# Seven products per two blocks in the first feed-forward layer, from its fifth block on

### Which function is being tuned?

```python
h = x * (1.0 + sc2) + sh2
f = jnp.square(jax.nn.relu(h @ w_ff1[l])) @ w_ff2[l]
x = layer_norm(ALPHA * x + gt2 * f, ln2_g[l], ln2_b[l])
...
# then the second layer: in-projection, delta rule, stick-breaking attention, router, mixture of experts
```

### What does the change do?

Blocks 0 to 3 stay. Blocks 4 to 31 are computed two at a time (`j` = 2 to 15). The 8 weight tiles of a block are split in two halves of the inner dimension, the tokens in two halves of 128, and the 2x2 by 2x2 block product is done in seven products (Strassen's scheme in Winograd's form), each of 4 `mm` of 128x128 weights by 128 tokens, in the four quarters of PSUM bank 0. The sums of weights S1 to S4 are made by GpSimd for every pair (two sets of buffers), the sums of tokens T1, T2 and T4 once by VectorE, and T3 in place in `hT`. VectorE folds the products in five steps (`first_layer_out`) and takes relu and square in one instruction, so ScalarE's relu and GpSimd's square go for these blocks. Products of `ff2` for the pair before the last stand between the first four and the last three products, and behind them. A few semaphores are merged for their number (`dnp`, `meta_v`), which is cut from the diff.

```diff
         fTr = arena(0, 16, NT)
-        frl = arena(4096, 4, NT)
+        FIRST = 2
+        WS = [arena(19200 + 2048 * n, 4, 512) for n in range(2)]
+        HS = [gnB[:, n, :].rearrange("p (k t) -> p k t", k=4) for n in range(2)] + [arena(4096, 4, P)]
+        p1f = arena(4608, P)
...
+        def ff1_chunk(c):
+            return AT["ffn"] + (0 if c == 0 else 2 * c - 1)
+
+        def ff1_blocks(j):
+
+            w = ring_at(ff1_chunk(j // 2)).rearrange("p (h k n) -> p h k n", h=2, k=4)
+            return [[w[:, h, :, (2 * (j % 2) + i) * P:(2 * (j % 2) + i + 1) * P] for h in range(2)] for i in range(2)]
+
+        def first_parts(j, n):
+
+            return 2 * (j - FIRST) + n
...
-            affine(1, 2)
+
+            def square(f):
+                pool.wait_ge(S.ff_rl, f + 1)
+                nc.gpsimd.tensor_tensor(fTr[:, f, :], fTr[:, f, :], fTr[:, f, :], ALU.mult).then_inc(S.ff_sq, 1)
+
+            def first_layer_sums(j):
+
+                landed_wait(pool, ff1_chunk(j // 2))
+                if j >= FIRST + 2:
+                    pool.wait_ge(S.f1_p, first_parts(j - 2, 2))
+                (a11, a12), (a21, a22) = ff1_blocks(j)
+                s1, s2, s3, s4 = [WS[j % 2][:, n, :].rearrange("p (k f) -> p k f", k=4) for n in range(4)]
+                sub, add = ALU.subtract, ALU.add
+                nc.gpsimd.tensor_tensor(s3, a11, a21, sub)
+                link(nc.gpsimd.tensor_tensor(s1, a21, a22, add))
+                link(nc.gpsimd.tensor_tensor(s2, s1, a11, sub))
+                nc.gpsimd.tensor_tensor(s4, a12, s2, sub).then_inc(S.f1_w, 1)
+
+            square(0)
+            square(1)
+            first_layer_sums(FIRST)
+            square(2)
+            square(3)
+            first_layer_sums(FIRST + 1)
+            pool.wait_ge(S.in_row1, 16)
+            pool.wait_ge(S.xn_tr, tr_count(2, 1))
+            g1_rows, b1_rows = [rowB[:, 1, n:n + 1, :].broadcast_to([P, T, DM]) for n in range(2)]
+            link(nc.gpsimd.tensor_tensor(X[:, :, :], X[:, :, :], g1_rows, ALU.mult))
+            first_layer_sums(FIRST + 2)
+            nc.gpsimd.tensor_tensor(X[:, :, :], X[:, :, :], b1_rows, ALU.add).then_inc(S.affine, 1)
             pool.wait_ge(S.affine, 2)
             rows(3, 1, S.in_row1)
-
-            for f in range(FT):
-                pool.wait_ge(S.ff_rl, f + 1)
-                if f >= 16:
-                    pool.wait_ge(S.y2_mm, (f - 16) // 2 + 1)
-                nc.gpsimd.tensor_tensor(fTr[:, f % 16, :], frl[:, f % 4, :], frl[:, f % 4, :], ALU.mult)\
-                    .then_inc(S.ff_sq, 1)
+            for j in range(FIRST + 3, FT // 2):
+                first_layer_sums(j)
...
             def ff1(f):
-                c, m = f // 4, f % 4
-                n = AT["ffn"] + (0 if c == 0 else 2 * c - 1)
-                if m == 0:
+                n = AT["ffn"]
+                if f == 0:
                     landed_wait(pe, n)
-                if f >= 4:
-                    pe.wait_ge(S.ff_rl, 1 if f == 4 else f)
                 w = ring_at(n).rearrange("p (k n) -> p k n", k=KD)
                 order = (0, 4, 5, 1, 2, 3, 6, 7) if f == 0 else range(KD)
                 for k in order:
@@ -2494,9 +2530,24 @@
                         pe.wait_ge(S.hT, k + 1)
                     if f == 0 and k >= 4:
                         pe.wait_ge(S.hk, KD + k - 3)
-                    last = mm(psum[:, f if f < 4 else 0, 0:NT], w[:, k, m * P:(m + 1) * P], hT[:, k, META:L2],
+                    last = mm(psum[:, f, 0:NT], w[:, k, f * P:(f + 1) * P], hT[:, k, META:L2],
                               start=(k == order[0]), stop=(k == order[-1]))
-                last.then_inc(S.used if m == 3 else S.ff_mm, 1)
+                last.then_inc(S.used if f == 3 else S.ff_mm, 1)
+
+            def first_product(j, i, frees=False):
+
+                (a11, a12), (_, a22) = ff1_blocks(j)
+                s1, s2, s3, s4 = [WS[j % 2][:, n, :].rearrange("p (k f) -> p k f", k=4) for n in range(4)]
+                t1, t2, t4 = HS
+                lhsT, rhs, at = {1: (a11, hT[:, 0:4, tok(0)], 0), 2: (a12, hT[:, 4:8, tok(0)], 1),
+                                 3: (s4, hT[:, 4:8, tok(1)], 1), 4: (a22, t4, 2), 5: (s1, t1, 0), 6: (s2, t2, 2),
+                                 7: (s3, hT[:, 0:4, tok(1)], 3)}[i]
+                for k in range(4):
+                    last = mm(psum[:, 0, at * P:(at + 1) * P], lhsT[:, k, :], rhs[:, k, :],
+                              start=(k == 0), stop=(k == 3))
+                    if k == 0 and frees:
+                        last.then_inc(S.used, 1)
+                return last
...
-                pe.wait_ge(S.ff_st, j + 1)
+                pe.wait_ge(S.ff_st, j + 2 if j == 0 else j + 3)
...
             for f in range(4):
                 ff1(f)
             gate_rows(1, 40, 4)
-            for c in range(1, 8):
-                whole = c < 5
-                ff1(4 * c)
-                if c == 1:
+            for j in range(FIRST, FT // 2):
+                done = 5 * (j - FIRST)
+                q = j - FIRST
+                whole = q < 8
+                landed_wait(pe, ff1_chunk(j // 2))
+                if j == FIRST:
+                    pe.wait_ge(S.ff_rl, 1)
+                    pe.wait_ge(S.ff_st, 1)
+                else:
+                    pe.wait_ge(S.f1_c, done)
+                first_product(j, 1)
+                first_product(j, 2)
+                pe.wait_ge(S.f1_w, j - FIRST + 1)
+                first_product(j, 6)
+                if j == FIRST:
+                    pe.wait_ge(S.ff_st, 3)
+                first_product(j, 7).then_inc(S.f1_p, 1)
+                if j == FIRST:
                     pe.wait_ge(S.ff_rl, 4)
                     pe.wait_ge(S.gtB, 2)
-                ff2(2 * c - 2, (5, 6, 1))
-                ff1(4 * c + 1)
-                ff2(2 * c - 2, (2, 3, 7, 4) if whole else (2, 3)).then_inc(S.y2_mm, 1)
-                ff1(4 * c + 2)
-                ff2(2 * c - 1, (5, 1))
-                ff1(4 * c + 3)
-                ff2(2 * c - 1, (2, 3)).then_inc(S.used, 1)
-                ff2(2 * c - 1, (6, 7, 4) if whole else (6,)).then_inc(S.y2_mm, 1)
+                ff2(q, (5, 1, 2, 7) if whole else (5, 1, 2))
+                pe.wait_ge(S.f1_c, done + 3)
+                first_product(j, 5)
+                first_product(j, 4)
+                first_product(j, 3, j % 2 == 1).then_inc(S.f1_p, 1)
+                last = ff2(q, (3,))
+                if j % 2:
+                    last.then_inc(S.used, 1)
+                ff2(q, (4, 6) if whole else (6,)).then_inc(S.y2_mm, 1)
             ff2(14, (1, 6, 5, 3, 2))
             ff2(15, (1, 6, 5, 3, 2))
...
-            for f in range(FT):
-                if f % 4 < 3:
-                    act.wait_ge(S.ff_mm, 3 * (f // 4) + f % 4 + 1)
+            for f in range(4):
+                if f < 3:
+                    act.wait_ge(S.ff_mm, f + 1)
                 else:
-                    c = f // 4
-                    act.wait_ge(S.used, AT["ffn"] + (0 if c == 0 else 2 * c - 1) + 1)
-                if f >= 4:
-                    act.wait_ge(S.ff_sq, f - 3)
-                nc.scalar.activation(frl[:, f % 4, :], psum[:, f if f < 4 else 0, 0:NT], ACT.Relu).then_inc(S.ff_rl, 1)
-                if f == 3:
-                    act.wait_ge(S.gt_mm, 2)
-                    nc.scalar.copy(gtB[:, 1, :], psum[:, 4:6, :].rearrange("p a b -> p (a b)")).then_inc(S.gtB, 1)
+                    act.wait_ge(S.used, AT["ffn"] + 1)
+                nc.scalar.activation(fTr[:, f, :], psum[:, f, 0:NT], ACT.Relu).then_inc(S.ff_rl, 1)
+            act.wait_ge(S.gt_mm, 2)
+            nc.scalar.copy(gtB[:, 1, :], psum[:, 4:6, :].rearrange("p a b -> p (a b)")).then_inc(S.gtB, 1)
...
             def token_sums(j):
-                dve.wait_ge(S.ff_sq, 2 * j + 2)
+                if j < FIRST:
+                    dve.wait_ge(S.ff_sq, 2 * j + 2)
                 (a11, a21), (a12, a22) = [[fTr[:, (2 * j + k) % 16, h * P:(h + 1) * P] for h in range(2)] for k in range(2)]
                 S1, S2, S3, S4 = SK[:, j % 2, 0, :], SK[:, j % 2, 1, :], SK3[:, j % 8, :], SK[:, j % 2, 2, :]
                 v.tensor_tensor(S3, a11, a21, ALU.subtract)
@@ -2994,11 +3057,46 @@
                 link(v.tensor_tensor(S2, S1, a11, ALU.subtract))
                 v.tensor_tensor(S4, a12, S2, ALU.subtract).then_inc(S.ff_st, 1)
 
+            def first_layer_out(j):
+
+                done = 5 * (j - FIRST)
+                at = 2 * j % 16 * NT
+                blocks = lambda a, n, step=1: scr[:, a:a + ((n - 1) * step + 1) * P]\
+                    .rearrange("p (n w) -> p n w", w=P)[:, 0:(n - 1) * step + 1:step, :]
+                bank = psum[:, 0, :].rearrange("p (n w) -> p n w", w=P)
+                both = lambda a: a.unsqueeze(1).broadcast_to([P, 2, P])
+
+                def step(ins, n):
+                    ins.then_inc(S.f1_c, 1)
+                    dve.wait_ge(S.f1_c, done + n)
+
```

(60 more changed lines are left out.)

### Where does the old version spend its time?

One profiled execution on the slowest core, in us unless ns is written; L12 is line 12 of the kernel. 1 busy time (PEld: TensorE's weight loads), 2 busy tenths in 40 slices (PEclk: granted clock), 3 DMA queues, 4 the chain that ended last, 5 costly groups with the idle time before them and its releaser, 6 DMA issues.

```text
span 893.4 us, 11955 instructions
## 1 busy us (share of the span) xinstructions
PE 851.8 (95%) x4903; PEld 545.6 (61%) x4903; DVE 365.2 (41%) x847; ACT 178.9 (20%) x365; POOL 87.1 (10%) x85
## 2 busy tenths in 40 slices
PE   6999899999999999999999999999988999999893
PEld 3446767866676774588868888877454334444331
DVE  5735846632233336655174532733255122111004
ACT  3226603100000000322224133431021111011001
POOL 0034241410101110210000000000030000000000
PEclk9999999999999999999999999999999999999898
DMA  9998785733344447022534222222897999999993
GB/s 369 426 422 304 268 346 202 316 154 124 118 169 189 189 188 282 1 94 95 189 102 182 95 95 94 104 95 95 356 390 258 404 361 420 422 421 425 420 413 130
DMA packets 23932, 217.23 MB, mean 243 GB/s; under 512 B 3068, under 2 KB 3348, under 8 KB 9154
## 3 DMA queue, kind: packets, MB, share of 16 engines
q1 hardware_dynamic: 21474, 205.76, 57.9%
q0 software_dynamic: 2400, 10.66, 3.2%
HBM read 215.50 MB, written 2.10 MB: 244 GB/s over the span
## 4 chain that ended last, share of the span: by engine, by line
PE 84%; DVE 5%; DMA 4%; SPq 3%; ACT 1%; issue 1%; DVEq 0%; POOLq 0%; ACTq 0%
PE psum L2497 12%; PE psum L2519 11%; PE psum L523 8%; PE psum L475 6%; PE psum L2278 6%; PE psum L1477 6%; PE psum L806 3%; PE psum L2470 3%; PE psum L2252 3%; PE psum L1532 3%; PE psum L1501 3%; DMA ring<-in_gates 3%; SPq L2120 2%; PE psum L600 2%; PE psum L1447 1%
## 5 line engine op out<-in xcount | busy, mean ns | idle before, releaser
L2497 PE MATMUL psum<-hT,ring 128*128 128x256 f32 x512 | 115.3, 379 | 0.0
L2497 PEld LDWEIGHTS psum<-hT,ring 128*128 128x128 f32 x512 | 97.1, 190 | 24.8 <-issue 13.1
L523 PE MATMUL psum<-hT,ring 128*128 128x272 f32 x320 | 74.2, 393 | 0.0
L1477 PE MATMUL psum<-ring,hT 128*32 128x512 f32 (+1 forms) x176 | 66.2, 610 | 4.1 <-issue 4.1
L1477 PE MATMUL psum<-scr,hT 128*32 128x512 f32 (+1 forms) x240 | 69.9, 629 | 0.1
L523 PEld LDWEIGHTS psum<-hT,ring 128*128 128x128 f32 x320 | 60.6, 190 | 12.9 <-issue 0.5
L2983 DVE TENSOR_TENSOR scr<-ring 128x512 f32<-128x512 f32 x16 | 11.1, 691 | 119.4 <-PE psum L2519 119.4
L2519 PE MATMUL psum<-scr 128*128 128x512 f32 x128 | 59.7, 592 | 0.0
L475 PE MATMUL psum<-hT,ring 128*128 128x256 f32 x256 | 58.6, 383 | 0.0
L2278 PE MATMUL psum<-ring,hT 128*128 128x512 f32 (+1 forms) x128 | 54.3, 588 | 2.1 <-ACT hT L2593 2.1
L475 PEld LDWEIGHTS psum<-hT,ring 128*128 128x128 f32 x256 | 47.5, 190 | 7.0 <-issue 0.6
(11 more groups left out here) (579 smaller groups left out, 1274.8 us busy)
## 6 DMA issues: line engine op xcount, KB each, us to landing
ring<-in_stream SPq DMA_DIRECT2D x54, 2048.0 KB, 9.4
ring<-in_downs SPq DMA_DIRECT2D x16, 1024.0 KB, 20.4
scr<-in_gates SPq DMA_DIRECT2D x7, 2048.0 KB, 29.2
ring<-in_gates SPq DMA_DIRECT2D x6, 2048.0 KB, 21.9
scr<-in_gates SPq DMA_DIRECT2D x9, 1024.0 KB, 11.7
scr<-in_stream SPq DMA_DIRECT2D x4, 2048.0 KB, 17.0
scr<-in_downs SPq DMA_DIRECT2D x6, 1024.0 KB, 12.8
rowB<-in_rows POOLq DMA_DIRECT2D x5, 1024.0 KB, 12.0
```

The lines of the kernel that those rows point to most:

```text
L523: last = mm(psum[:, g % 4, 0:L2], w[:, k, m * P:(m + 1) * P], hT[:, k, :], start=(k == 0), stop=(k == KD - 1))
L1477: last = mm(psum[i * w:(i + 1) * w, 2, :], xg[p % 2][:, k, i * w:(i + 1) * w], block_of(GATE[e], k), start=(k == 0), stop=(k == KD - 1))
L2497: last = mm(psum[:, f if f < 4 else 0, 0:NT], w[:, k, m * P:(m + 1) * P], hT[:, k, META:L2], start=(k == order[0]), stop=(k == order[-1]))
```

### What were the times without the change?

| what | value |
|---|---|
| time, median of 3 runs | 897.41 us (895.39 to 897.5) |
| span of the profiled execution | 893.4 us |
| TensorE busy | 851.8 us (95%) |
| VectorE busy | 365.2 us (41%) |
| ScalarE busy | 178.9 us (20%) |
| GpSimd busy | 87.1 us (10%) |
| chain that ended last, by engine | PE 84%, DVE 5%, DMA 4%, SPq 3% |
| chain, largest lines | L2497 12%, L2519 11%, L523 8% |

### Did it help?

New time over old: 1.0251, so slower.

The kernel got slower: 917.75 us (median of 4 runs, 916.12 to 920.25) against 896.4 us (median of 4 runs, 894.4 to 897.5) for the kernel before. The ratio is 1.0251, with a 95% interval of 1.0221 to 1.0281. The forecast was 891 us.

The account below looks back on a forecast made before the run. The prediction took TensorE to bound the two feed-forward layers. Fourteen pairs saving 0.47 us each, 6.6 us in all, with no new stalls, gave 891 us, range 884 to 899.

Parts of the forecast that it names:

- TensorE as the limit, and its saving: Two feed-forward layers: TensorE's gapless matmuls bound them; seven products take 6.4 us against 6.9, fourteen pairs save 6.6 us.
- VectorE's times: Each round: old sums 3.8 us plus three folding steps 1.1, ready at about 5.1 us; TensorE asks at 6.3 to 7.1.
- GpSimd's load: First layer's weight sums on GpSimd: 4 x 1.15 = 4.6 us of a round of 10.7 to 12.4 us, no stall.
- The rival: GpSimd and VectorE slow each other; VectorE's 5.1 us exceed 7, TensorE stalls about 1 us per pair: 905 us; slower 0.13.

### Why was the prediction wrong?

**The cause.** In each round, that is in the time of one pair of blocks of the first layer, VectorE makes its sums of weights and tokens for the second layer and then folds the products of the first in five steps; TensorE needs the third fold before the pair's last three products. The change put GpSimd instructions that read SBUF beside VectorE instructions with two operands in SBUF, and each of the latter waited for the end of the former: VectorE's weight sums of the second layer went from 0.69 us to between 0.92 and 1.75 us, and a 128x128 sum from 0.28 to 4.58 us beside GpSimd's 4.54 us on `X`. TensorE waited 19.8 us for the third fold in all and ran part of what followed at half clock: 917.75 us against 896.4 before. With nothing changed but the moment at which GpSimd starts its sums (two other GpSimd instructions, on `X`, moved ahead in both), the time fell from 910.71 to 890.34 us; with GpSimd's sums moved to VectorE it was 885.98 us.

**TensorE as the limit, and its saving: right.** The forecast was 0.47 us per pair, 6.6 us in all, from a row of 128-column matmuls at a pitch of 0.115 us. The pitch was 0.112 us, which makes the seven products 56 x 0.112 = 6.3 us against 6.9 us for two blocks before. A round without stalls took 12.26 us instead of 12.91, or 10.55 instead of 11.2: about 0.65 us per pair, 9 us in all. With the weight sums on VectorE the kernel took 885.98 us against 894.42 for the kernel before in the same runs, 8.4 us less. The term was too small by about 2 us.

The Trainium skill says in "TensorE: Matmul & The Clock Gate", section "LDWEIGHTS (loading the stationary operand)", that a weight load takes about its columns divided by 1.2 in ns, which makes an estimate of 107 ns for 128 columns. The pitch of 0.112 us, loads and matmuls alike, is near that; which of the two sets the pitch was not tried.

**VectorE's times: the step that failed.** The forecast said that VectorE has the third fold 5.1 us after the round began (its terms, 3.8 and 1.1 us, add up to 4.9) and TensorE asks after 6.3 to 7.1 us, and closed with "So nothing stalls, with margins near 1 us". It took 0.69 us per weight sum from rows in which GpSimd did nothing at the time. Beside GpSimd's sums the four take 5.0 us, not 2.8, and in a round from the middle of the stage the fold was ready 7.3 us after the start (246.74 to 254.08 us), and TensorE's next weight load waited 1.05 us for it. With the same chain and nothing beside it (the version with the sums on VectorE, which come after the third fold) it was ready after 5.05 us. A margin of 1 us was priced with durations of engines running alone, while the change itself made them run together. So the length of the chain alone was judged rightly: with GpSimd's sums left out from the fourth pair on, or made at another moment, TensorE waited for no third fold in those rounds.

**GpSimd's load: right as a sum, wrong as the question.** 4.6 us was forecast for GpSimd's four sums, and alone they take 5.1 us (1.27 each), 6.2 us in contention, of a round of 12 us. That it had time to spare said nothing on whom it held up.

**The rival: right in kind, too small, and given too little weight.** The forecast named this very mechanism as the way to a slower kernel, at 905 us from 1 us of stall per pair, with a chance of 0.13. It overlooked two things. The diff also moves two GpSimd instructions of 4.5 and 4.95 us on `X` into the first rounds, where there is no slack for them: of the 30.1 us that the change lost in the stage against the version with the sums on VectorE, 14.3 fell before the start of the fourth round. Not all of that is theirs: with the two alone moved back ahead, 6.8 us were still lost there, and the kernel took 910.71 us, 7 us less than the change. And a stall costs clock as well: after 1.94 us of idle TensorE the next 16 matmuls ran at 0.50 of the clock, and two of the last rounds took 14.38 instead of 12.75 us. The row that could have told was in the trace before the change: GpSimd's first `X` instruction of 4.94 us at 157.90 us, beside a weight sum of VectorE of 5.01 us that takes 0.69 us elsewhere. The rows on which the forecast rests all lie later.

```profile
...
157.90 4.94 POOL L2165 TENSOR_TENSOR X<-X,rowB 128x2048 f32<-128x2048 f32 x1
158.37 5.01 DVE L2984 TENSOR_TENSOR scr<-ring 128x512 f32<-128x512 f32 x1
...
```

These two rows of the timeline of the kernel before show the mechanism of the whole case. They cost nothing there: TensorE's first product of the second layer began at 173.01 us, almost 10 us after the stretched sum ended, and did not wait.

**What stays open.** After the stage the profiled execution is 3.4 us longer than before (533.4 against 530.0 us), and it is the slowest of the four runs. The other complete versions, and the one without most of GpSimd's sums, have 528.5 to 530.8 us there, so it does not look like a part of this cause; nothing was tried on it. How much of the 14.3 us of the first rounds is wait and how much clock (the granted clock was 0.90, 0.86 and 0.80 in the three stretches from 169 to 214.7 us, against 1.00 in the version with the sums on VectorE) was not separated by a run either.

### What carries over to other kernels?

Work given to GpSimd is free for VectorE only if GpSimd's reads of SBUF do not meet VectorE instructions with two operands in SBUF: look in the trace for a moment at which both run, and price VectorE's chain with those durations. When they meet, ask first whether the busy engine has a wait that the work fits into (here VectorE's 3 to 5 us between folds took all the sums, and gave the best time, 885.98 us), and if not, start GpSimd's work at a moment when VectorE reads PSUM or waits (890.34 us). A chain with 1 us of margin on the path of TensorE is worth shortening by order alone: moving 1.2 us of VectorE's sums behind the third fold brought 13 us (910.71 to 897.59 us), though the contention stayed.

### What did the runs show of the hardware?

- The holding is by the whole instruction. Beside a GpSimd instruction of 4.54 us, a VectorE sum of 128x128 took 4.58 us; beside ones of 1.27 us, VectorE and GpSimd took turns, at 1.6 to 1.75 us each. The Trainium skill says the same in "SBUF — State Buffer", section "SBUF: two separate sides": the port pair that both share is an exclusive lock, not a split of bandwidth, for VectorE instructions with two SBUF inputs only against GpSimd instructions that read SBUF. The runs agree on each part: copies held VectorE (0.95 instead of 0.69 us), fills did not (0.69 us), and folds with one operand in PSUM stayed at 0.42 us beside a running GpSimd sum.
- A GpSimd copy of 128x512 took 0.62 us alone, a sum of two 1.27 us and a fill 0.52 us.
- The granted clock fell to 0.50 for the next 16 matmuls after TensorE had been idle for 1.94 us, but not in every round with such a wait: of five rounds at the end of the change, two had it.
